# Eight layer-one experts narrowed on chip from f32 staging buffers, in a two-layer MoE trunk

**Profile.** One profiled execution on the slowest core, in us unless ns is written; L12 is line 12 of the kernel. 1 busy time (PEld: TensorE's weight loads), 2 busy tenths in 40 slices (PEclk: granted clock), 3 DMA queues, 4 the chain that ended last, 5 costly groups with the idle time before them and its releaser, 6 DMA issues.

```text
span 1938.3 us, 34786 instructions; the slowest of 8 cores (1881.7 to 1938.3 us)
## 1 busy us (share of the span) xinstructions
PE 1611.8 (83%) x11562; PEld 929.6 (48%) x11562; DVE 899.1 (46%) x1755; ACT 819.3 (42%) x1334; POOL 522.7 (27%) x547
## 2 busy tenths in 40 slices
PE   5798878859988597888699999999886699796888
PEld 1344323435544354743355555656433365564743
DVE  2355757753433132476644444444347334232374
ACT  2342575512222122267567766666433122222263
POOL 1002035124235233554100100000001334443445
PEclk9899989979999799899889999999998799998899
DMA  8999999679999974939989999999002789597932
GB/s 158 183 111 110 127 111 111 111 232 241 225 238 213 227 257 105 319 86 127 115 109 118 131 115 116 117 113 131 5 22 98 257 296 337 182 342 202 286 128 109
DMA packets 75693, 320.99 MB, mean 166 GB/s; under 512 B 15747, under 2 KB 16387, under 8 KB 57328
## 3 DMA queue, kind: packets, MB, share of 16 engines
q0 software_dynamic: 56928, 261.29, 70.8%
q1 hardware_dynamic: 18000, 56.24, 8.7%
q10 hardware_dynamic: 576, 1.05, 0.2%
HBM read 410.23 MB, written 146.80 MB: 287 GB/s over the span
## 4 chain that ended last, share of the span: by engine, by line
PE 65%; DMA 9%; issue 9%; DVE 8%; ACT 6%; another core or an unknown queue 1%; POOL 1%; SPq 0%; DVEq 0%; ACTq 0%; POOLq 0%
PE ps L1222 13%; PE ps L1235 6%; PE ps L2325 5%; PE ps L638 4%; PE ps L2088 4%; DMA ysd<-ysb,r_yrow 4%; PE ps L2045 4%; PE ps L655 3%; PE ps L2444 3%; PE ps L2391 2%; PE ps L2349 2%; PE ps L2421 2%; DMA ring<-w_moe 2%; DMA h<-xT 2%; PE ps L2396 2%
## 5 line engine op out<-in xcount | busy, mean ns | idle before, releaser
L1222 PE MATMUL ps<-xTT,ring 128*128 128x384 bf16 (+15 forms) x2240 | 324.8, 305 | 61.7 <-DMA ring<-w_moe 23.2
L1222 PEld LDWEIGHTS ps<-xTT,ring 128*128 128x128 bf16 x2240 | 210.3, 100 | 176.5 <-issue 83.3
L2497 ACT ACTIVATE pt<-ps,cst_s 128x512 bf16<-128x512 f32 (+1 forms) x352 | 196.0, 587 | 89.9 <-PE ps L2396 54.2
L1726 DVE TENSOR_TENSOR hdn<-ps,sgs 128x384 bf16<-128x384 f32 (+15 forms) x140 | 66.6, 486 | 275.6 <-PE ps L1222 192.2
L565 POOL DMA_DIRECT2D w<-w_moe x78 | 40.5, 521 | 508.7 <-PE ps L2396 207.6
L1235 PE MATMUL ps<-ring,hdn 128*128 128x512 bf16 x736 | 164.7, 379 | 9.9 <-DVE hdn L1726 8.2
L1332 ACT ACTIVATE sgs<-ps 128x384 f32<-128x384 f32 (+15 forms) x140 | 59.1, 435 | 229.4 <-PE ps L1222 179.6
L2088 PE MATMUL ps<-xgC,wpg 128*128 128x512 bf16 x512 | 125.1, 389 | 14.0 <-DVE xgC L2165 14.0
L638 PE MATMUL ps<-xgA,w 128*128 128x512 bf16 x512 | 123.2, 396 | 8.9 <-DVE xgA L544 6.5
L2325 PE MATMUL ps<-xgD,wh 128*128 128x512 bf16 x512 | 123.7, 386 | 4.4 <-DVE qT L2534 3.6
L1009 POOL DMA_INDIRECT ysd<-ysb,r_yrow x89 | 89.5, 1006 | 135.5 <-ACT ysb L1342 78.5
(11 more groups left out here) (304 smaller groups left out, 2739.9 us busy)
## 6 DMA issues: line engine op xcount, KB each, us to landing
w<-w_moe POOLq DMA_DIRECT2D x78, 1024.0 KB, 28.5
ring<-w SPq DMA_DIRECT2D x30, 1024.0 KB
ring<-w_moe POOLq DMA_DIRECT2D x18, 1024.0 KB, 29.2
yT<-h SPq DMA_DIRECT2D x32, 256.0 KB
h<-xT SPq DMA_DIRECT2D x28, 256.0 KB, 13.0
wh<-w_qkv POOLq DMA_DIRECT2D x8, 768.0 KB, 18.9
xr<-xrow SPq DMA_DIRECT2D x20, 256.0 KB, 2.4
w<-w_pw POOLq DMA_DIRECT2D x8, 512.0 KB, 17.2
```

The source lines that it names most:

```text
L1222: mm = T.matmul(PS[b][:, 0:n], lhsT=wsl(l, e, j, k, hc * 128, 128), rhs=xTT[:, m % 2, k, 0:n], start=k == 0, stop=k == NC8 - 1)
L1726: V.tensor_tensor(out=hdn[:, mi % 2, hc, 0:n], in0=PS[psr.slot('gu', l, e, hc, 1)][:, 0:n], in1=sgs[:, sgsr.slot(l, e, hc), 0:n], op=ALU.m ...
L2497: ex = A.activation(out=pt_[:, s, a:z], in_=PS[psr.slot('s', hh, i)][:, a:z], func=AF.Exp, bias=cst[:, CO['ab'] + hh * 17 + d:CO['ab'] + h ...
```

**Starting point.**

| what | us or as given |
|---|---|
| median of 3 executions (lowest, highest) | 1937.21 (1919.8, 2012.68) |
| the profiled execution: own time; span of the slowest core | 1939.58; 1938.3 |
| spans of the 8 cores | 1881.7 to 1938.3 |
| busy share of the span: TensorE, VectorE, ScalarE, GpSimd | 83%, 46%, 42%, 27% |
| 18 loads of 1 MB `ring<-w_moe`, issue to landing, median | 29.2 |
| 30 casts `w<-w_moe` of layer one, first and last issue | 63.1, 214.4 |
| ScalarE copy of 128x512 f32 from PSUM; VectorE | 0.587; 0.691 |
| ScalarE, VectorE busy, 429 to 765 us | 78.01, 103.83 |

**Computes.**

```python
for i in range(DEPTH):
    xn = rms_norm(h, g_mix[i])
    h = h + (conformer_conv if i % 2 == 0 else moba_attention)(xn, ...)
    h = h + hier_moe(rms_norm(h, g_ffn[i]), ...)
    h = h + sigmoid(rms_norm(h, g_ple[i]) @ ple_w_gate[i]) * (p[i] @ ple_w_proj[i])

def hier_moe(xn, ...):            # 2 of 16 experts for each token
    y = zeros_like(xf)
    for e in range(16):           # w_gate, w_up: (1024, 512), w_down: (512, 1024)
        hdn = silu(xf @ w_gate[e]) * (xf @ w_up[e])
        y = y + combine[:, e:e + 1] * (hdn @ w_down[e])
```

**Modification.** Experts 0 to 7 of layer one have no bf16 copy any more, so 24 instead of 30 casting DMAs run under the convolution. Each of these experts, and each spare, now comes as f32 in six pieces of 1 MB through three staging buffers (`stg`, in the place of the first ring slot), and ScalarE narrows the even pieces and VectorE the odd ones into one of two ring slots (`to_bf16`), in the course of the expert before: two pieces after its second hidden chunk, two after its fourth, two after its evictions. The experts' pieces are issued by SyncE, the spares' by GpSimd. A down waits separately for the last third of its weights. The order of the experts changes too.

```diff
@@ -22,6 +22,7 @@
 CAP = 384
 XROWS = CAP + 128
 NBR = 3
+NST = 3
 NSP = 2
 SPARES = (2, 1)
 PROF = ((CAP,) * 16, (384, 384, 368, 360, 352, 340, 312, 288, 276, 256, 232, 216, 204, 192, 184, 176))
@@ -43,7 +44,7 @@
 NPT = 4
 NGB = 6
 NPX = 3
-ND = 6
+ND = 8
 SKIP = float(2 * NROW)
 
 
@@ -298,9 +299,11 @@
         d_w1 = [sig(f'd_w1_{c}', 16) for c in range(NC8)]
         d_w2, d_io = sig('d_w2', 16), sig('d_io', 16)
         d_cast0, d_cast1 = [sig(f'd_cast0_{e}', 16) for e in range(NE)], sig('d_cast1', 16)
-        d_own = [sig(f'd_own{i}', 16) for i in range(ND)]
+        d_st = [sig(f'd_st{i}', 16) for i in range(NST)]
+        act_wv, dv_wv = sig('act_wv'), sig('dv_wv')
         d_sl = [sig(f'd_sl{i}', 16) for i in range(NBR)]
-        d_ring = [sig(f'd_ring{i}', 16) for i in range(NBR)]
+        d_ring = [sig(f'd_ring{i}', 16) for i in range(2)]
+        d_rdn = [sig(f'd_rdn{i}', 16) for i in range(2)]
         d_xr = [sig(f'd_xr{i}', 16) for i in range(16)]
         d_xt = [sig(f'd_xt{i}', 16) for i in range(2)]
         d_y = [sig(f'd_y{i}', 16) for i in range(NYB)]
...
@@ -372,6 +375,7 @@
         by_dve = (1, 3)
 
         ring = at("ring", [128, NBR, 3 * NIN], BF16, ARENA)
+        stg = at("stg", [128, NST, 2048], F32, ARENA)
         wfull = at("wfull", [128, 16, 16], F32, ARENA + 73728)
         ovf = at("ovf", [128, 8, NOV], F32, ARENA + 74752)
         ov0 = at("ov0", [128, 8, NSP], I32, ARENA + 75072)
...
@@ -868,7 +874,7 @@
                 psr.done(('pw2', tt, co), dv_h)
 
 
-        seqs = ([6, 7, 0, 8, 1, 9, 2, 10, 3, 11, NE, 4, 12, 5, NE + 1, 13, 14, 15],
+        seqs = ([8, 0, 1, 9, 2, 10, 3, 11, 4, 12, NE, 5, 13, 6, NE + 1, 7, 14, 15],
                 [0, 1, 15, 2, 14, 3, 13, 4, 12, 5, NE, 11, 6, 10, 7, 9, 8])
 
         def cols(l, e):
@@ -878,7 +884,10 @@
             return -(-cols(l, e) // 128)
 
         def direct(l, e):
-            return l == 0 and e < ND
+            return l == 0 and (e < ND or e >= NE)
+
+        def rslot(l, e):
+            return ringr.slot(l, e) if l else 1 + ring0.slot(l, e)
 
 
         def y_ends(l):
@@ -892,18 +901,52 @@
         def bc(ap, n):
             return ap.unsqueeze(2).to_broadcast([128, 16, n])
 
-        def sp_load_w(l, n):
-            seq, NEX = seqs[l], len(seqs[l])
-            e = seq[n]
-            i, free = ringr.take(l, e) if n >= NBR else (ringr.slot(l, e), ringr.free(l, e))
-            if e >= NE or direct(l, e):
+        def sp_load_w(n):
+            e = seqs[0][n]
+            i = ring0.slot(0, e)
+            for j in range(3):
+                if j == 0:
+                    Y.wait_ge(*d_cast0[e].at(2))
+                    if n >= 2:
+                        Y.wait_ge(*pe_gu.at(0, seqs[0][n - 2], 3, 1))
+                if j == 2 and ring0.free(0, e):
+                    Y.wait_ge(*ring0.free(0, e))
+                Y.dma_start(out=ring[:, 1 + i, j * NIN:(j + 1) * NIN],
+                            in_=w16[0][e - ND, :, j * NIN:(j + 1) * NIN]).then_inc(*(d_rdn if j == 2 else d_ring)[i].up(0, e, j))
+
+        def sp_stage(e, lo=0, hi=6):
+            for k in range(lo, hi):
+                i, free = stgr.slot(0, e, k), stgr.free(0, e, k)
+                if free:
+                    Y.wait_ge(*free)
+                Y.dma_start(out=stg[:, i, :], in_=w_moe[0][e, :, k * 2048:(k + 1) * 2048]).then_inc(*d_st[i].up(0, e, k))
+
+        def pool_stage_spare(e):
+            for k in range(6):
+                i, free = stgr.slot(0, e, k), stgr.free(0, e, k)
+                if free:
+                    G.wait_ge(*free)
+                G.indirect_dma_start(stg[:, i, :], None, w32_rows[0],
+                                     bass.IndirectOffsetOnAxis(ov0[:, 2 + k, e - NE:e - NE + 1], 0),
+                                     bounds_check=last_all, oob_is_err=False).then_inc(*d_sl[i].up(0, e, k))
+
+        def to_bf16(E, sig_, n, *chunks):
+            e = seqs[0][n] if n < len(seqs[0]) else None
+            if e is None or not direct(0, e):
                 return
-            if free:
-                Y.wait_ge(*free)
-            for j in range(3):
-                Y.wait_ge(*d_cast0[e].at(2))
-                Y.dma_start(out=ring[:, i, j * NIN:(j + 1) * NIN],
-                            in_=w16[l][e - (0 if l else ND), :, j * NIN:(j + 1) * NIN]).then_inc(*d_ring[i].up(l, e, j))
+            for k in chunks:
+                i = stgr.slot(0, e, k)
+                E.wait_ge(*(d_sl if e >= NE else d_st)[i].at(0, e, k))
+                if n >= 2:
+                    E.wait_ge(*pe_gu.at(0, seqs[0][n - 2], 3, 1))
+                elif k < 2:
+                    for x in xr_last(0):
+                        E.wait_ge(*d_xr[xr_slot(0, x)].at(0, x))
+                if k >= 4 and ring0.free(0, e):
+                    E.wait_ge(*ring0.free(0, e))
+                copy = A.copy if E is A else V.tensor_copy
+                copy(out=ring[:, rslot(0, e), k * 2048:(k + 1) * 2048], in_=stg[:, i, :]).then_inc(*sig_.up(0, e, k))
+                stgr.done((0, e, k), sig_)
 
         def sp_rows(l, tt):
             for i in range(tt * 4, tt * 4 + 4):
@@ -919,22 +962,25 @@
                 for tt in range(NTT):
                     sp_rows(l, tt)
                 return
-            for n in range(NBR):
-                ringr.take(l, seq[n])
+            for x in seq:
+                ring0.take(l, x)
+                for k in range(6) if direct(l, x) else ():
+                    stgr.take(l, x, k)
             sp_rows(l, 0)
             sp_rows(l, 1)
             sp_rows(l, 2)
             Y.wait_ge(*pe_p2.at(NTT - 1, NC8 - 1))
-            sp_load_w(l, 0)
-            sp_rows(l, 3)
             for i in range(4, 8):
                 Y.wait_ge(*d_xr[xr_slot(l, i)].at(l, i))
-            sp_load_w(l, 1)
-            for i in xr_last(l):
-                Y.wait_ge(*d_xr[xr_slot(l, i)].at(l, i))
-            sp_load_w(l, 2)
-            for n in range(NBR, NEX):
-                sp_load_w(l, n)
+            sp_load_w(0)
+            sp_stage(seq[1], 0, NST)
+            sp_rows(l, 3)
+            sp_stage(seq[1], NST)
+            for n in range(2, NEX):
+                if seq[n] < ND:
+                    sp_stage(seq[n])
+                elif seq[n] < NE:
+                    sp_load_w(n)
 
         last_row = G.to_reg(S_LEN - 1)
         last_y = G.to_reg(NROW - 1)
@@ -961,15 +1007,6 @@
                     G.indirect_dma_start(xt[:, b, a, :], None, xr, bass.IndirectOffsetOnAxis(tokx[:, a, e:e + 1], 0),
                                          bounds_check=last_row, oob_is_err=False).then_inc(*d_xt[b].up(l, e, a))
 
-        def pool_own_w(l, e):
-            i, free = ringr.slot(l, e), ringr.free(l, e)
-            if free:
-                G.wait_ge(*free)
-            for j in range(3):
-                G.dma_start(out=ring[:, i, j * NIN:(j + 1) * NIN].rearrange("p (a n) -> p a n", n=2048),
-                            in_=w_moe[l][e, :, j * NIN:(j + 1) * NIN].rearrange("p (a n) -> p a n", n=2048)
-                            ).then_inc(*d_own[e].up(l, j))
-
         def pool_slot_w(l, n):
             e = seqs[l][n]
             i, free = ringr.slot(l, e), ringr.free(l, e)
@@ -986,7 +1023,7 @@
             if free:
                 G.wait_ge(*free)
             for j in range(6):
-                G.indirect_dma_start(ring[:, i, j * 2048:(j + 1) * 2048], None, w16_rows[l] if l else w32_rows[l],
+                G.indirect_dma_start(ring[:, i, j * 2048:(j + 1) * 2048], None, w16_rows[l],
                                      bass.IndirectOffsetOnAxis(ov0[:, 2 + j, e - NE:e - NE + 1], 0),
                                      bounds_check=last_all, oob_is_err=False).then_inc(*d_wov[e - NE].up(l, j))
 
@@ -1020,11 +1057,6 @@
                 G.wait_ge(*dv_h.at(l, NTT - 1, c))
                 G.tensor_scalar(out=hg[l][:, c, :], in0=h[:, c, tts(NTT - 1)], scalar1=P('g_ffn', l * 8 + c), scalar2=None,
                                 op0=ALU.mult).then_inc(*po_xn.up())
-            if l == 0:
-                G.wait_ge(*pe_p2.at(NTT - 1, NC8 - 1))
-                for e in seq[0:2]:
-                    if direct(l, e):
-                        pool_own_w(l, e)
             G.wait_ge(*po_xn.now())
             G.wait_ge(*act_rstd.at('B', l, NTT - 1))
             G.wait_ge(*pe_rt.at(l, 'row', 7))
@@ -1040,8 +1072,6 @@
             if l:
                 pool_slot_w(l, 1)
                 pool_slot_w(l, 2)
-            elif direct(l, seq[2]):
-                pool_own_w(l, seq[2])
             for n in range(NEX):
                 if n + 2 < NEX:
                     pool_load_x(l, n + 2)
@@ -1049,9 +1079,9 @@
                     pool_store_y(l, seq[n - 1])
                 if n >= NEX - 2:
                     pool_load_gate(l, n - (NEX - 2))
-                if n and n + 2 < NEX and direct(l, seq[n + 2]):
-                    pool_own_w(l, seq[n + 2])
-                if n + 2 < NEX and seq[n + 2] >= NE:
```

(31 more changed lines are left out.)

**Forecast.** With DMA time in layer one's expert stage unchanged, the prediction took the order of loads and stores to decide. 1937 us less 20 for the y stores plus 10 for staging gave about 1927 us, range 1893 to 1965.

**After the run.** Run time went up by 0.81%.

The changed kernel takes 1949.1 us (median of 20 executions) against 1930.83 us (20 executions of the kernel before): ratio 1.0081, 95% interval 1.0059 to 1.0104. It is a little slower, about 16 us by the ratio; the forecast was about half a per cent faster. In some executions of either kernel the cores of one die run slower at a lower granted clock; the medians here include those executions and the ratios leave them out. The profiled execution's slowest core, core 3, spans 1957.2 us.

The account below looks back on a forecast made before the run.

Parts of the forecast that it names:

- The range of what could be won (some 50 us): Expert stage of layer one: it takes 336 us against about 284 of TensorE work, so at most some 50 us.
- A narrowing load costs an estimated 21 us of DMA time, an f32 one 18.5: Expert loads of layer one: engine time per expert, estimated from queue shares, 21 us narrowed by DMA and 18.5 as f32.
- no 17 us were saved: Expert stage: loading six experts and a used spare as f32 instead of narrowing them was to save about 17 us.
- That DMA time in the stage stays as it is: Expert stage: about 17 us saved by f32 loads, about 19 added by experts six and seven, so DMA time stays unchanged.
- The casts under the convolution win nothing: Convolution, ahead of the expert stage: it waits for none of the six casts that go, so nothing is won.
- The y stores leave the loads' queue, 20 us back: Expert stage: y stores no longer share the software queue with the loads; 20 us of hole and clock come back.
- Less prefetch, two staged experts in a row, late pieces: 10 us: Expert stage: less prefetch, adjacent staged experts and pieces holding up ScalarE and VectorE cost 1 us for each of ten experts.
- The strongest way to the other side: Expert stage: late pieces stop both engines, TensorE waits some 5 us per staged expert, 1980 us; slower by over 2% had 0.20.

**Why the prediction was wrong.**

The prediction was 1927 us, a little faster than before, within a range of 1893 to 1965. The measured 1949.1 us (ratio 1.0081, interval 1.0059 to 1.0104) lies in the range and on the other side of no change. All of the loss is in the expert stage of layer one: 332.9 us before, 357.4 after.

**Main cause.** The route through the staging buffers. With the same eight experts, in the same order, narrowed by the DMA into three ring slots, the stage took 335.9 us, so the staged route costs 21.5 of the 24.5 us. Three staging buffers hold half an expert (3 of 6 MB) ahead of TensorE, where a ring slot held a whole one, and a buffer comes free only when ScalarE or VectorE reaches the copy at its place in the program. When one f32 expert follows another, the second one's loads start late: while the expert ahead of the first such pair was computed, the DMA engines were half idle (share 0.51; by the old route they were full, 1.01), and the next period took 24.3 us instead of 16.9. That pair costs 7.4 us; 11.9 lie at the second spare and the f32 experts on both sides of it, and 3.7 at the bf16 expert right behind the first pair. The first spare and the f32 expert behind it are as late by the old route (1.1 us apart), and the long middle, where f32 and bf16 experts alternate, takes the same time by both. With six f32 experts, put so that none follows another, the period of expert 0 fell from 24.3 to 16.9 us and the stage from 337.6 to 327.2, the latter within the scatter of the cores. TensorE was idle 12 us longer in the stage by the staged route, and the same matmuls kept it busy 11 us longer (301.2 against 290.4) at a lower granted clock (0.925 against 0.943).

Not shown is how the 21.5 us divide between the depth, the two ring slots in place of three, and the fixed places of the copies. No deeper staging was tried (the buffers fill the first ring slot), and no other place of the copies. With every copy made twice the stage took 14.7 us more. The 21.5 us are also net of whatever it is worth that the y stores have left the loads' queue.

**The range of what could be won (some 50 us).** It was read rightly from TensorE's holes; half of the f32 bytes left out took 39 us off the changed stage (357.4 to 318.5). This change touched none of it.

**A narrowing load costs an estimated 21 us of DMA time, an f32 one 18.5.** This is a step that failed. Alone on all eight cores they took 18.4 and 18.5 us. The 21 us came from a subtraction that charged the gathers and stores of rows on the same queue at the rate of plain loads, 2.94 us per MB. In the changed kernel, where that queue carries no narrowing load, it took 3.30 us per MB (27.2% of 420 us for 34.61 MB), so at least a part of the error lies there. So no 17 us were saved, and the two experts that left the bf16 copy added 9.3 us of DMA time each (18.5 against 9.2). That DMA time in the stage stays as it is was therefore wrong by about 19 us. It was still not the main cause: with the old route the same two experts lengthened the stage by 3 us.

**The casts under the convolution win nothing.** Right: the stage began at 427 us before and 431 after.

**The y stores leave the loads' queue, 20 us back.** This is the term that missed by most. The mechanism came, on core 1 the wait of VectorE for them fell from 39.8 to 2.5 us, but no 20 us came back: in the middle of the stage the periods are the same by both routes. With eight experts narrowed by the DMA, core 1 still waited 29.5 us on VectorE and 27.1 on ScalarE for these stores, and its stage was 34 us shorter than in the changed kernel. So those waits did not set the pace. What moving the stores alone would give was not run.

**Less prefetch, two staged experts in a row, late pieces: 10 us.** The right mechanism, too small a size: at least 21.5 us. It was charged evenly, 1 us for each staged expert, as part of the time of a copy. It falls due by place: near nothing in the alternating middle, 7 to 12 us at the first pair and at the second spare, and 1 us at the first.

Together: 20 us less and 10 more were forecast; measured in the stage were 21.5 more from the route, net of the stores, and 3 more from the two experts.

**The strongest way to the other side** had both engines held by a late piece ahead of the evictions, at each staged expert, TensorE losing its clock, and 1980 us. It is half right. Late pieces do hold both engines (98.5 us on VectorE and 53.8 on ScalarE, core 1), and the lower clock costs about half of the route's 21.5 us; but the loss does not come at each staged expert.

**What to carry to other kernels.**

Before a load is moved to another route, ask how many bytes can be under way ahead of their reader by each route, and what has to run before a buffer comes free; then look at the places where the large consumers follow one another or follow a short one. The price of the transfer can be the same and the time still differ. When the price of a transfer is worked out by subtraction from a shared queue, measure it alone; here that estimate was wrong by 2.6 us of 21 and hid 19 us of DMA time. And a wait that vanishes pays only if it ended last: another wait beside it takes its place.

**What the runs showed of the hardware.**

- A DMA that narrows f32 to bf16 on its way into SBUF reads as fast as a plain f32 load: it wrote 171 GB/s, so read 342, against 340, with all eight cores loading. The same narrowing from DRAM to DRAM wrote only 111 GB/s, 28.3 us for an expert against 18.4.
- ScalarE takes 1.90 us and VectorE 1.23 us to narrow 128x2048 f32 in SBUF, against 0.59 and 0.69 us for 128x512 f32 from PSUM.
